# A streaming encoder trunk on one core: the feed-forward and the odd projection with all tokens in Strassen products

## The chip, the cores and the metric

One core of one Trainium2 chip. The metric is the device time of one execution in microseconds. The kernel before took 3689.0 us, the median of three runs (3682.94 to 3695.1).

## The reference, cut to what matters

Two layers over 1152 tokens: 1024 of a prompt and 8 sequences of 16. Each layer is a mixer and a feed-forward, each behind an RMSNorm whose result is scaled and shifted by a conditioning vector (one for the prompt, one for each short sequence):

```python
h = rms_norm(x, norm_mix_w[layer]) * (1.0 + sc_m) + sh_m
# layer 1: mix = hgrn2(h @ w_in_c) @ w_out_c          w_in_c (1024, 4096)
x = x + g_m * mix
h = rms_norm(x, norm_ffn_w[layer]) * (1.0 + sc_f) + sh_f
x = x + g_f * ((jax.nn.silu(h @ w_gate[layer]) * (h @ w_up[layer])) @ w_down[layer])
# w_gate, w_up (1024, 2816), w_down (2816, 1024)
```

Everything is float32.

## The kernel before

x is kept transposed in `g.xT`: feature on the partitions (8 tiles of 128), 1152 tokens along the row. A float32 product is made of three products in a shorter format (fp32r): weight and token operand are both split into a high part (a cast) and a low part (the difference), and high x high, low x high and high x low are added in PSUM.

The two feed-forwards (`ffn`, called for layers 0 and 1) and the projection of the odd layer (`project_gates`) share the class `Mixed`. It works in groups of two output tiles: gate and up of 128 hidden features in the feed-forward (22 groups), query and gate or forget and value of one head in the odd projection (16 groups; groups 4 to 11 are the forget ones). The two output tiles, and the two halves of the 1024 input features (`HALF` = 4 tiles of 128 each), make a 2 x 2 block matrix of weights A11, A12, A21, A22.

The tokens are in three chunks of `CH` = 384. Two chunks are a second 2 x 2 block matrix, and the 2 x 2 product is made with seven block products instead of eight (Strassen's scheme in Winograd's form): P1 to P7 with the sums S1 to S4 of weights and the differences T1 to T4 of tokens. Each is `product`, 4 k x 3 matmuls of 384 columns. The third chunk (`far`: 256 tokens of the prompt and the 128 of the sequences, and ten columns with the shifts, 394 in all) is multiplied plainly: 2 outputs x 8 k x 3. A group is thus 84 matmuls of 384 columns and 48 of 394. The order on TensorE is written out in `pe_group`.

Each engine has its own order by hand, and they meet at semaphores. SyncE loads the weights of the next group into `g.raw`. ScalarE makes the high parts of the weights (`high`), copies partial results from PSUM (`take_p1`, `take_u2`, `take_u3`) and does the activations. GpSimd makes the sums and all low parts of the weights (`low`). VectorE adds the products together (`add_c11`, `add_c12`, `take2`), multiplies by the RMSNorm factor `rstd` (`weigh1`) and adds the shifts. High and low weights have four slots each (`SLOTS`).

At the beginning of a phase the token operands are made beside the first group (`act_first`, `dve_first`, `pe_first`): the direct parts B11, B21, B22 and the far chunk are split, the differences T1 to T4 are built and split, and the sums of squares become `rstd`.

After its groups the feed-forward multiplies by `w_down`, its input read back from DRAM (`g.hidden`) in parts of 2, 4, 4, 4, 4 and 4 tiles (`parts`), 8 output tiles for each part, 3 chunks of 384. `add_tile` adds each result to x.

Of the kernel before, what the change touches and what calls it, by code (L numbers as in the profile page):

```python
# [112 lines left out]
def prologue(nc, g, A):  # L113
# [6 lines left out]
    with Phase(nc, "pro") as ph:  # L120
# [69 lines left out]
        def _(pool):  # L190
# [45 lines left out]
            then(nc.gpsimd.memset(g.level_mask[:, :, :], 0.0))  # L236
            for i, h in enumerate((8, 4, 2, 1)):
                v = g.level_mask[:, i, :].rearrange("p (m u j) -> p m u j", u=2, j=h)[:, :, 1, :]
                then(nc.gpsimd.memset(v, 1.0))
                keep(v, 0, 1, [[-2 * h, P // (2 * h)], [0, h]])  # L240
                keep(v, h - 1, -1, [[2 * h, P // (2 * h)], [0, h]])
            then(nc.gpsimd.tensor_copy(g.level_mask[:, 4, :], g.ident[:, :]))
# [486 lines left out]
def project_gates(nc, g, weights):  # L729
# [17 lines left out]
    with Phase(nc, "in_c") as ph:  # L747
        first_out, room = ph.sb("out", [P, T]), ph.sb("out_room", [P, HALF * CH])
        out = (first_out[:, :], room[:, 0:T])
        room2 = ph.sb("room2", [P, HALF * CH])  # L750
        m = Mixed(nc, g, ph, 1, 0, n_pairs, out[0], out[1], room[:, :], room2[:, :])
        bias = m.bias
# [8 lines left out]
        near, far_added = (m.near1, m.near2), (m.far1_added, m.far2_added)  # L761
        block = ph.block()

        def room_free(eng, u, j):
            if j and kind(j - 1, u) == FORGET:
                eng.wait_ge(log_done, forgets(j))
            elif j:
                eng.wait_ge(stored[u], 16 * (others(j) if u == 0 else j))

        @block.sync  # L770
        def _(sp):
# [7 lines left out]
            def to_pT(row, ap, signal):  # L779
                sp.dma_start(g.pT[row * P:(row + 1) * P, HALO:HALO + T], ap).then_inc(signal, 16)  # L780
# [5 lines left out]
            def store(j):  # L786
                h = head(j)
                if kind(j, 0) == FORGET:
                    sp.wait_ge(log_done, forgets(j + 1))
                    to_pT(3 * HC + h, log, log_stored)  # L790
                    sp.wait_ge(keys_done, forgets(j + 1))
                    to_pT(h, keys, keys_stored)
# [8 lines left out]
            for j in range(n_pairs):  # L801
# [6 lines left out]
                if j == half + HC + 1:  # L808
                    sp.wait_ge(log_stored, 16 * HC)
                    sp.wait_ge(keys_stored, 16 * HC)  # L810
                    sp.wait_ge(stored[1], 16 * (half + HC))
# [4 lines left out]
            sp.wait_ge(stored[0], 16 * HC)  # L816
            sp.wait_ge(stored[1], 16 * 2 * HC)

        @block.gpsimd
        def _(pool):  # L820
# [38 lines left out]

            def sums_of_pair(j):  # L860
# [9 lines left out]
                elif i == len(LEVELS) + 2:  # L870
                    set_row_half()

            m.pool_first(pool)
            for j in range(1, n_pairs):
                m.pool_group(pool, j, lambda: sums_of_pair(j))

        @block.tensor
        def _(pe):
            m.pe_first(pe)
            for j in range(1, n_pairs):  # L880
# [3 lines left out]
        def _(act):  # L884
            def activate(j, u):
                act.wait_ge(near[u], j + 1)
                act.wait_ge(far_added[u], j + 1)
                f = ACT.Identity if kind(j, u) == VALUE else ACT.Silu
                ins = nc.scalar.activation(out[u][:, 0:TP], out[u][:, 0:TP], f, bias=bias[:, u, 0:1])
                if f == ACT.Silu:  # L890
                    ins = nc.scalar.activation(out[u][:, TP:T], out[u][:, TP:T], f)
                ins.then_inc(act_done[u], 1)

            def add_shift(j):
                act.wait_ge(near[0], j + 1)
                act.wait_ge(far_added[0], j + 1)
                nc.scalar.activation(out[0][:, 0:TP], out[0][:, 0:TP], ACT.Identity, bias=bias[:, 0, 0:1]
                                     ).then_inc(biased, 1)
# [15 lines left out]
            m.act_first(act)  # L914
            for j in range(1, n_pairs):
                i = j - 1
                if j > 1:
                    m.act_ahead(act, j)
                if kind(i, 0) == FORGET:
# [5 lines left out]
                    m.act_second(act, j)  # L925
# [4 lines left out]
                else:  # L930
                    if j == 1:
                        take_u3(0)
                        m.act_second(act, 1)
                        activate(0, 0)
                    else:
                        activate(i, 0)
                        take_u3(i)
                        m.act_second(act, j)
# [2766 lines left out]
HC = 8  # L3705
# [754 lines left out]
```

## Time and profile before

| | us |
|---|---|
| median of the three runs | 3689.0 |
| span of the profiled execution | 3692.1 |
| TensorE busy | 3509.3 (95%) |
| VectorE busy | 2152.4 (58%) |
| GpSimd busy | 1586.5 (43%) |
| ScalarE busy | 1153.1 (31%) |

The page gives no other time of the profiled execution than its span. The three phases that the change touches begin at 1253.4 us (feed-forward of layer 0, to 2068.6), 2068.4 (odd projection, to 2464.4) and 2851 (feed-forward of layer 1, to 3665.6). PE is TensorE, DVE VectorE, ACT ScalarE, POOL GpSimd. "ffn_" and "in_c_" before the name of a tile are the two kinds of phases. L1513 is the matmul of `product`, L1942 that of the down projection, L1448 is `low`, L1599 is `high`.

### The profile page before, as it was taken

To read this page: it belongs to the slowest core of one execution; us is meant where nothing else is said; L and a number is where in the kernel's file an instruction comes from. 1 tells how busy PE (TensorE), PEld (TensorE's weight loads), DVE (VectorE), ACT (ScalarE), POOL (GpSimd) and SP (SyncE) were. 2 spreads that over 40 slices of the span, in tenths; PEclk is the share of its full clock that TensorE was granted. 3 is DMA by queue.
4 is the path that set the end of the run, shared out by engine and by line. 5 is a ranking of instruction groups with operands and counts; after the bars stand their busy time and mean duration, and the time that the engine had idled before them with its cause. 6 is when DMAs were issued, how large, how long until landed. Compare 5 with 4: busy or idle time off the path is not lost. (4 is left out here: it accounts for less than half of the span.)

```text
span 3692.1 us, 69547 instructions
## 1 busy us (share of the span) xinstructions
PE 3509.3 (95%) x29505; PEld 3303.3 (89%) x29505; DVE 2152.4 (58%) x3107; ACT 1153.1 (31%) x1973; POOL 1586.5 (43%) x1261
## 2 busy tenths in 40 slices
PE   8999998998989899999999899989979999999998
PEld 7999976887759899999999899987769899999998
DVE  6443655664884765555544845547766755555446
ACT  3000115653640233333200444535541433332010
POOL 4222222220003377777523378840033677776331
PEclk9999998998999999999999999999989999999999
DMA  7454540102331122222422133333341122223322
GB/s 234 159 187 155 180 140 23 33 23 65 93 95 47 36 66 72 71 70 70 125 88 75 57 124 120 127 125 99 100 150 62 54 72 70 70 70 117 97 86 75
DMA packets 396908, 349.04 MB, mean 95 GB/s; under 512 B 20275, under 2 KB 363857, under 8 KB 391486
## 3 DMA queue, kind: packets, MB, share of 16 engines
q1 hardware_dynamic: 391024, 323.93, 28.1%
q10 hardware_dynamic: 5454, 20.73, 1.4%
q8 instruction: 230, 3.77, 0.4%
q0 software_dynamic: 128, 0.02, 0.2%
q14 instruction: 72, 0.59, 0.1%
HBM read 254.68 MB, written 89.96 MB: 93 GB/s over the span
## 5 line engine op out<-in xcount | busy, mean ns | idle before, releaser
L1513 PE MATMUL ffn_acc<-ffn_BH,ffn_WH 128*128 128x384 f32 x1232 | 417.2, 339 | 24.2 <-DVE ffn_BL L1725 12.6
L1513 PE MATMUL ffn_acc<-ffn_BL,ffn_WH 128*128 128x384 f32 x1232 | 415.5, 337 | 0.0
L1513 PE MATMUL ffn_acc<-ffn_BH,ffn_WL 128*128 128x384 f32 x1232 | 414.9, 337 | 0.0
L1448 POOL TENSOR_TENSOR ffn_WL<-raw,ffn_WH 128x512 fp32r<-128x512 f32 x176 | 283.1, 1610 | 259.4 <-ACT ffn_WH L1599 259.4
L1942 PE MATMUL ffn_acc<-ffn_BH,ffn_WH 128*128 128x384 f32 x1056 | 353.1, 334 | 8.5 <-DVE ffn_BL L2006 4.3
L1942 PE MATMUL ffn_acc<-ffn_BL,ffn_WH 128*128 128x384 f32 x1056 | 352.7, 334 | 0.0
L675 PE MATMUL in_ab_acc<-hH,in_ab_wH 128*128 128x384 f32 (+2 forms) x840 | 287.6, 344 | 3.4 <-ACT hH L518 3.4
L1448 POOL TENSOR_TENSOR ffn_WL<-ffn_S,ffn_WH 128x512 fp32r<-128x512 f32 x176 | 274.6, 1570 | 33.8 <-ACT ffn_WH L1599 33.8
L675 PE MATMUL in_ab_acc<-hL,in_ab_wH 128*128 128x384 f32 (+2 forms) x840 | 282.3, 339 | 1.2 <-DVE hL L536 1.2
L1513 PEld LDWEIGHTS ffn_acc<-ffn_BH,ffn_WH 128*128 128x128 f32 x1232 | 233.0, 189 | 32.0 <-POOL ffn_WL L1448 14.5
L2015 DVE SCALAR_TENSOR_TENSOR xT<-ffn_acc,mod,xT 128x768 f32<-128x768 f32 x96 | 97.6, 1017 | 253.6 <-PE ffn_acc L1942 253.6
L1513 PE MATMUL ffn_acc<-ffn_hH,ffn_WH 128*128 128x394 f32 x704 | 239.7, 341 | 5.2 <-DVE ffn_hL L1757 4.3
L1513 PE MATMUL ffn_acc<-ffn_hH,ffn_WL 128*128 128x394 f32 x704 | 240.6, 342 | 0.0
L1513 PE MATMUL ffn_acc<-ffn_hL,ffn_WH 128*128 128x394 f32 x704 | 240.3, 341 | 0.0
L1942 PE MATMUL ffn_acc<-ffn_BH,ffn_WL 128*128 128x384 f32 x1056 | 239.7, 334 | 0.0
L1513 PEld LDWEIGHTS ffn_acc<-ffn_BH,ffn_WL 128*128 128x128 f32 x1232 | 233.2, 189 | 0.0
L1513 PEld LDWEIGHTS ffn_acc<-ffn_BL,ffn_WH 128*128 128x128 f32 x1232 | 233.1, 189 | 0.0
L1912 POOL CAST ffn_WH<-raw 128x512 fp32r<-128x512 f32 (+1 forms) x96 | 59.4, 619 | 345.8 <-PE ffn_acc L1942 310.1
L1942 PEld LDWEIGHTS ffn_acc<-ffn_BH,ffn_WH 128*128 128x128 f32 x1056 | 198.2, 188 | 9.7 <-DVE ffn_BL L2006 4.9
L1599 ACT CAST ffn_WH<-ffn_S 128x512 fp32r<-128x512 f32 x176 | 109.0, 621 | 303.3 <-POOL ffn_S L1455 137.1
L1942 PEld LDWEIGHTS ffn_acc<-ffn_BL,ffn_WH 128*128 128x128 f32 x1056 | 198.2, 188 | 0.0
L675 PE MATMUL in_ab_acc<-hH,in_ab_wL 128*128 128x384 f32 (+2 forms) x840 | 196.6, 339 | 0.0
(686 smaller groups left out, 8820.6 us busy)
## 6 DMA issues: line engine op xcount, KB each, us to landing
spare<-in_ada_w SPq DMA_DIRECT2D x42, 1024.0 KB, 5.2
hidden<-ffn_up SPq DMA_DIRECT2D x44, 576.0 KB, 2.8
raw<-in_w_gate SPq DMA_DIRECT2D x44, 512.0 KB, 3.8
raw<-in_w_up SPq DMA_DIRECT2D x44, 512.0 KB, 3.9
raw<-in_w_down SPq DMA_DIRECT2D x80, 256.0 KB, 2.7
pT<-in_ab_out ACTq DMA_DIRECT2D x34, 576.0 KB, 3.5
raw<-in_w_in_ab SPq DMA_DIRECT2D x34, 512.0 KB, 4.7
raw<-in_w_in_c SPq DMA_DIRECT2D x32, 512.0 KB, 4.1
```

The costliest lines, as they stand in the source:

```text
L675: return self.nc.tensor.matmul(self.acc[0:rows, u, c, 0:n], w[:, u, k, 0:rows], x[:, k, c * CH:c * CH + n], start=(k == 0 and w is self.wH ...
L1448: self.nc.gpsimd.tensor_tensor(self.WL[:, slot], src, self.WH[:, slot].bitcast(F32), ALU.subtract).then_inc(lo, 1)
L1513: ins = self.nc.tensor.matmul(self.acc[:, bank, 0:n], w[:, slot, k, :], x(low, k), start=start and k == 0 and w is self.WH and low == 0, s ...
L1599: self.nc.scalar.copy(self.WH[:, slot], src).then_inc(hi, 1)
L1912: nc.gpsimd.tensor_copy(hi, w).then_inc(down_hi, 1)
L1942: ins = nc.tensor.matmul(acc[:, pair + c if c < 2 else third, 0:CH], w[:, slot, k, :], x[:, k, chunk(c)], start=k == 0 and w is m.WH and x ...
L2015: stt(xs, acc[:, pair:pair + 2, 0:CH], gate[:, n, 0:1], xs, ALU.mult, ALU.add)
```

## The change

The tokens are laid out anew for `Mixed`. A row has four quarters of 292 columns: 256 tokens of the prompt, 32 tokens of two short sequences, the shifts of these two sequences, the shift of the prompt, and one column of zeros. Two quarters are one block, so that all tokens are in the 2 x 2 matrix and there is no far chunk. A block product accumulates in two banks of PSUM and is 4 k x 3 x 2 matmuls of 292 columns. The first two groups of a phase (`PLAIN`) are made with the eight plain block products, for which only the direct parts are needed; T1, T2, T4 and then T3 are made meanwhile, two k at a time, in rooms of one row. T3 takes the place of B12. The weights go through a ring of three slots in the order of use.

```diff
-SLOTS = 4
+RING = 3
+QTRS, QP, QS_ = 4, TP // 4, NS * LS // 4
+QX = QP + QS_
+QC = QX + 4
...
+        pool.wait_ge(self.b_lo, 4 * (HALF + 1))
+        for i, (out, a, b) in enumerate(((e11, e12, e11), (e12, e22, e12), (e22, e22, e11), (e21, e21, e22))):
+            tt(out, a, b, ALU.subtract).then_inc(self.te_set, 1)
+            pool.wait_ge(self.te_set, i + 1)
+        for i, (slot, e) in enumerate(((T1, e11), (T2, e22), (T4, e21))):
+            self.low_edges(pool, i, slot, e)
...
     def pool_group(self, pool, j, meanwhile=None):
...
-    def product(self, slot, bank, x, start=True, stop=True, n=CH, before=None):
+    def product(self, w, bank, which, start=True, stop=True, before=None):
+        slot = w % RING
         for k in range(HALF):
             if before:
                 before(k)
+            for weights, sides in ((self.WH, (self.BH, self.BL)), (self.WL, (self.BH,))):
+                for side in sides:
+                    for q in range(2):
+                        ins = self.nc.tensor.matmul(
+                            self.acc[:, bank + q, 0:QC], weights[:, slot, k, :], side[:, which, k, q, :],
...
+    def pe_plain(self, pe, j):
+        w, product = first_weight(j), self.product
...
+        pe.wait_ge(self.w_lo, w + 1)
+        if j == 0:
+            product(w, BX, B11, stop=False, before=columns(0))
+            pe.wait_ge(self.w_lo, w + 2)
+            product(w + 1, BX, B21, start=False, before=columns(1)).then_inc(self.x_mm, 1)
+            product(w, BY, B12, stop=False, before=columns(2)).then_inc(self.a11_used, 1)
+            self.token_sums(pe)
+            product(w + 1, BY, B22, start=False, before=columns(3)).then_inc(self.y_mm, 1)
...
+    def act_head(self, act):
...
+        for n in range(3):
+            self.t_high(act, 0, n)
+        self.take_gate(act, 0)
+        act.wait_ge(self.raw1_in, 16)
+        self.high(act, 4, self.A11)
+        self.weigh(act, 2)
+        self.weigh(act, 3)
+        self.high_edges(act, 0, T1, self.samples(0, 0))
+        self.t_high(act, 1, 0)
+        self.high(act, 5, self.A12)
+        act.wait_ge(self.raw2_in, 32)
+        self.t_high(act, 1, 1)
+        self.high(act, 6, self.A21)
+        self.t_high(act, 1, 2)
+        act.wait_ge(self.te_set, 4)
+        nc.scalar.copy(self.edges(self.BH, T2), self.samples(1, 1)).then_inc(self.te_hi, 1)
+        nc.scalar.copy(self.edges(self.BH, T4), self.samples(1, 0)).then_inc(self.te_hi, 1)
...
-    parts = (2, 4, 4, 4, 4, 4)
+    parts = (4, 6, 6, 6)
...
+                for k in range(EARLY):
+                    sp.dma_start(stage_of(k), g.hidden[k * P:(k + 1) * P, :]).then_inc(u_first, 16)
...
         def _(pool):
-            m.pool_first(pool)
-            for j in range(1, N):
+            m.pool_head(pool)
+            m.pool_plain(pool, 1)
+            for j in range(PLAIN, N):
                 m.pool_group(pool, j)
...
-            m.dve_first(dve)
...
+            m.dve_head(dve)
+            m.of_pair(dve, 0)
             m.weigh1(dve, 0)
-            m.take2(dve, 0)
+            m.of_pair(dve, 1)
+            m.weigh2(dve, 0)
             multiply(0)
-            for j in range(1, N):
-                dve.wait_ge(hidden_done, j)
-                m.take_far(dve, j, 0)
+            m.dve_t3(dve)
+            m.weigh1(dve, 1)
+            m.weigh2(dve, 1)
+            multiply(1)
```

`pool_head` begins with the low parts of group 0's weights, with the square of the last row of x and its addition to the sums (ScalarE and TensorE did these), and ends with the part shown; `low_edges` waits for ScalarE's copy of the edge (the samples and shifts of a difference) and makes its low part. `pool_plain(1)` then makes the low parts of group 1, A11 first. `of_pair` makes the differences of two k for T1, T2 and T4: for each, a difference and, after ScalarE's high part (`t_high`), its low part.

The down projection works on four quarters of 288 columns, in parts of 4, 6, 6 and 6 tiles. The first four hidden tiles (`EARLY`) are read back while the last groups run; four tiles of x are parked in DRAM for that (`g.parked`) and fetched back. In the odd projection a result is stored with two DMAs, and the masks of the HGRN stage (`g.level_mask`) are set there and not in the prologue.

## Rows read from the trace of the kernel before

**Rows 1.** The page's busy times: us, share of the span, instructions.

```profile
PE 3509.3 (95%) x29505; PEld 3303.3 (89%) x29505; DVE 2152.4 (58%) x3107; ACT 1153.1 (31%) x1973; POOL 1586.5 (43%) x1261
```

**Rows 2.** Busy time of each engine by stretch, with instructions and granted clock.

```profile
core 0: us, PE busy (x) PEld busy (x) DVE busy (x) ACT busy (x) POOL busy (x), PEclk, DMA share, GB/s
1253.40:1320.00 66.60, 51.35 (x253) 45.56 (x251) 58.50 (x75) 39.92 (x71) 40.36 (x25) 0.92 0.15 44
1320.00:1789.00 469.00, 469.00 (x2668) 469.00 (x2668) 242.46 (x304) 153.31 (x262) 352.09 (x243) 1.00 0.22 72
1810.00:2060.00 250.00, 250.00 (x1444) 250.00 (x1444) 127.01 (x198) 19.76 (x17) 76.10 (x80) 1.00 0.27 83
1789.00:2068.60 279.60, 275.28 (x1585) 274.36 (x1584) 147.73 (x228) 23.23 (x20) 85.00 (x93) 1.00 0.29 87
2068.40:2130.00 61.60, 47.82 (x226) 43.26 (x225) 54.40 (x71) 41.74 (x72) 35.31 (x23) 0.89 0.26 89
2130.00:2464.40 334.40, 334.40 (x1902) 334.11 (x1900) 165.64 (x217) 149.03 (x223) 267.92 (x208) 1.00 0.35 119
```

**Rows 3.** Line L1942, the down projection: idle us before it, times, until whom.

```profile
  DVE ffn_BL L2006: 9.2, 4
  DVE ffn_S L2021: 4.2, 2
```

**Rows 4.** Timeline of TensorE in the HGRN stage: start, us, how many.

```profile
2547.18 0.87 PE L4142 MATMUL hgrn_bank<-hgrn_sums,hgrn_lf_tok 128*128 128x256 f32 x6
```

**Rows 5.** Groups by line and form, 1400 to 1500 us: busy, mean ns, idle.

```profile
L1998 DVE SCALAR_TENSOR_TENSOR ffn_up<-ffn_up,ffn_bias,ffn_gated 128x1024 f32<-128x1024 f32 x4 | 9.5, 2376 | 0.0
L2000 DVE TENSOR_TENSOR ffn_up<-ffn_up,ffn_gated 128x128 f32<-128x128 f32 x5 | 6.9, 1377 | 0.0
L1814 DVE TENSOR_TENSOR ffn_up<-ffn_up,ffn_bias 128x128 f32<-128x128 f32 x4 | 5.2, 1294 | 0.1
L1804 DVE TENSOR_TENSOR ffn_up<-ffn_up,ffn_rstd 128x768 f32<-128x768 f32 x4 | 3.8, 958 | 0.1
L1801 DVE TENSOR_TENSOR ffn_up<-ffn_up,ffn_acc 128x384 f32<-128x384 f32 x4 | 2.2, 554 | 3.8 <-PE ffn_acc L1513 3.8
...
L1616 ACT COPY ffn_gated<-ffn_acc 128x384 f32<-128x384 f32 x5 | 2.4, 480 | 8.5 <-DVE ffn_up L2000 8.5
L1599 ACT CAST ffn_WH<-raw 128x512 fp32r<-128x512 f32 x17 | 10.5, 620 | 10.7 <-PE ffn_acc L1513 10.7
L1952 ACT ACTIVATE ffn_gated<-ffn_gated,ffn_bias 128x1024 f32<-128x1024 f32 x4 | 4.6, 1154 | 3.6 <-DVE ffn_gated L1794 3.6
...
L1448 POOL TENSOR_TENSOR ffn_WL<-ffn_S,ffn_WH 128x512 fp32r<-128x512 f32 x20 | 30.7, 1546 | 0.0
L1455 POOL TENSOR_TENSOR ffn_S<-raw 128x512 f32<-128x512 f32 x4 | 5.2, 1290 | 0.0
```

**Rows 6.** Timeline of a forget group of the odd projection: ScalarE, GpSimd, VectorE.

```profile
2321.40 1.17 ACT L902 ACTIVATE xT<-xT 128x1152 f32<-128x1152 f32 x1
2322.60 1.17 ACT L904 ACTIVATE xT<-xT 128x1152 f32<-128x1152 f32 x1
2323.67 0.61 ACT L1599 CAST in_c_WH<-raw 128x512 fp32r<-128x512 f32 x1
...
2324.51 2.46 DVE L968 SCALAR_TENSOR_TENSOR xT<-in_c_out,xT 128x1152 f32<-128x1152 f32 x1
```

**Rows 7.** Timeline of VectorE and GpSimd, alone and beside each other.

```profile
45.51 7.17 DVE L536 SCALAR_TENSOR_TENSOR hL<-xT,scale,hH 128x1024 fp32r<-128x1024 f32 x3
46.70 2.92 POOL L548 TENSOR_TENSOR in_ab_out<-xT,scale 128x1024 f32<-128x1024 f32 x1
...
1290.78 2.19 DVE L1738 SCALAR_TENSOR_TENSOR ffn_sq<-xT,scale,ffn_sq 128x384 f32<-128x384 f32 x4
1301.13 1.30 POOL L1448 TENSOR_TENSOR ffn_WL<-raw,ffn_WH 128x512 fp32r<-128x512 f32 x1 [3.30 <-ACT ffn_WH L1599]
```

More of the change, by code:

```diff
@@ new lines, in low_edges, with pool_plain @@
+    def low_edges(self, pool, i, slot, e):
+        pool.wait_ge(self.te_hi, i + 1)
+        self.nc.gpsimd.tensor_tensor(self.edges(self.BL, slot), e, self.edges(self.BH, slot).bitcast(F32), ALU.subtract
+                                     ).then_inc(self.te_lo, 1)
+    def pool_plain(self, pool, j):
+        w = first_weight(j)
+        pool.wait_ge(self.raw1_in, 16 * j)
+        self.low(pool, w, self.A11)
+        self.low(pool, w + 1, self.A12)
+        pool.wait_ge(self.raw2_in, 16 * (j + 1))
+        self.low(pool, w + 2, self.A21)
+        self.low(pool, w + 3, self.A22)
+        self.low_edges(pool, 3, T3, self.samples(0, 1))
@@ L1510, in product @@
                 before(k)
-            for w, lows in ((self.WH, (0, 1)), (self.WL, (0,))):
-                for low in lows:
-                    ins = self.nc.tensor.matmul(self.acc[:, bank, 0:n], w[:, slot, k, :], x(low, k),
-                                                start=start and k == 0 and w is self.WH and low == 0,
-                                                stop=stop and k == HALF - 1 and w is self.WL, skip_group_check=True)
-        return ins
-    def mixed(self, slot, bank, which, **more):
-        return self.product(slot, bank, lambda low, k: (self.BH, self.BL)[low][:, which, k, :], **more)
@@ L1521, in far @@
-    def far(self, slot, bank, half, first, before=None):
-        return self.product(slot, bank, lambda low, k: (self.hH, self.hL)[low][:, half * HALF + k, 0:CH + SHIFTS],
-                            start=first, stop=not first, n=CH + SHIFTS, before=before)
-    def token_sums(self, pe, c):
-        if c == 0 and self.tail:
-            pe.wait_ge(self.sq_done, 1)
-        if c == 2:
-            pe.wait_ge(self.ln_done, 1)
-        parts = (self.g.sumsq, self.sq) if self.tail else (self.g.sumsq,)
-        for x in parts:
-            ins = self.nc.tensor.matmul(self.acc[:, BSUM + c % 2, 0:CH], self.g.ones[:, :], x[:, c * CH:(c + 1) * CH],
-                                        start=x is parts[0], stop=x is parts[-1])
-        ins.then_inc(self.sums_mm, 1)
@@ L1881, in _ @@
                     store(j - 1)
[L1882 to L1883 removed]
+                if j == 3:
+                    park()
+                if j == EARLY + 3:
+                    load_early()
             load_down(0)
             load_down(1)
+            for k in range(EARLY):
+                unpark(k)
             store(N - 1)
```

1079 lines of the change are left out of this document (592 added, 487 removed).

## The prediction, written before the changed kernel had run

> **What bounds the kernel now.** I read the busy times first, to see which engine is full: the matmul engine has work in flight for 95% of the span, and no other engine is above 58% [rows 1]. Next the stretches by stage [rows 2], which show where that 95% is complete and where not. In the body of each feed-forward (469.0 us with 2668 matmuls) and of the odd projection (334.4 us with 1902) the engine never stops, and one matmul costs 175.8 ns from start to start. A group (two output tiles) has 132 of them, 23.2 us. What is not full is the beginning of each of the three phases: from the last matmul of the phase before to 1320.0 us, the 66.6 us hold 51.35 us of matmuls, the clock at 0.92 of full speed. So I count from the ends: the mixed part of the first feed-forward ends at 1789.0; twenty groups of 23.2 us before that is 1325.0; the first two groups took 71.6 us from 1253.4, where two full ones are 46.4. In the odd projection the same count gives 2464.1 - 14 x 23.2 = 2139.3, and 70.9 us. These lost 25 us per phase, and the price of a matmul, are all that the change can move; the down projection runs at 250.0/1444 = 173.1 ns a matmul [rows 2] and loses some 5 us in 279.6, at two waits of its start [rows 3].
>
> **The price of a matmul of 292 columns.** The whole forecast hangs on it. Of the group's 132, 84 have 384 columns and cost 173.3 ns as in the down projection; so the 48 of 394 columns cost (23200 - 84 x 173.3)/48 = 180 ns, more than their ten columns can explain. Their rows lie 396 numbers apart in memory, those of 384 lie 384 apart. The nearest shorter one of the same number format is the 256-column product of the HGRN stage: six in 0.87 us, of which the last is 0.28 long, gives 0.59/5 = 118 ns [rows 4]. Between 118 at 256 and 173.3 at 384, 0.43 ns a column, 292 columns cost 133.8 ns. The new rows are 292 apart, so I add 1.5 ns for what the 394 ones show: 135.3 ns. The ends: 133 (nothing added) and 137.5 (all of the 394s' surplus). For the down projection's 288 columns, evenly spaced, 132.5 ns (131 to 133.5).
> The Trainium skill, "TensorE: Matmul & The Clock Gate", section "Back-to-back issue gap", has columns/2.4 + 2.5 ns; by it the 384s would cost 162.5 ns and the 292s 124.2, the full groups would save 0.79 us each and not 0.47, and the time would fall by some 17 us more than in my sum. The rows give 13 ns and not 2.5 above the bare columns at 384, and 11.6 at 256, so this is no more than a part of the second rival.
>
> **Full groups.** A new one has 7 products x 4 x 3 x 2 quarters = 168 matmuls: 22.73 us against 23.20. There are 20 + 14 + 20 = 54: 54 x 0.47 = **-25.4 us** (-46 at 133 ns, 22.34 us a group; -5 at 137.5).
> Does anything else become late in them? Products now last 24 x 135.3 ns = 3.25 us and the far products, 2.15 us each, are no longer between those that hand a bank over. Feed-forward: the sixth product needs the copy of the first, which overwrites `gated`, which the previous group's multiply must have read. From the end of the previous P4: add 0.55 grown to 0.8, weighing 0.96 grown to 1.4 by 1152 columns, shifts 1.29, multiply 2.38 and 1.38, copy 0.48 grown to 0.7 [rows 5], with the handovers 8.5 us; P6 starts 3 x 3.25 = 9.75 us after. It holds by a microsecond. The weights: a ring of three gives each slot two products, 6.5 us, for the high copy and the low part (0.62 + 1.3 to 1.6 us); VectorE and GpSimd have the time (POOL 352 of 469 us before, with one low part of eight gone). U3's copy waits behind the Silu: P3's end + 0.8 + 1.4 + 0.3 + 1.5 + 0.7, near 5.5 of 6.5 us. Odd projection, eight forget groups: the A12 copy stands in ScalarE's queue behind the two 1.17 us activations [rows 6], and its low part now ends about 9.8 to 10.8 us after P3, where P2 starts at 9.75; and the two 2.45 us logs put the first copy at about 9.7. I take 0.5 us for each forget group: **+4 us** (0 to 12).
>
> **The beginning of a phase.** Two plain groups have 192 matmuls each, 26.0 us, 3.2 us more than a full one. They are there so that the differences can be made beside them; when does the second begin? Time 0 is where the queues start, 3.1 us after the last matmul. VectorE has two scalings of the samples (1.4), 16 splits of 512 columns at 0.68 (four of 384 take 2.19 us, 768 take 0.96 [rows 5, 7]) and 4 edges at 0.44: 12.6 us. GpSimd meanwhile has three low parts of 1.29 and the square and sum of the last row, 1152 columns, 2.9 each. The rows show that such operations exclude each other: beside GpSimd's 1024-column product of 2.92 us, three splits of 1024 columns, near 1.3 us each by the 768-column row, take 7.17 [rows 7]. So the works add: 1.4 + 12.6 + 9.7 = 23.7 us until the fourth operand is split. TensorE follows it, then runs four more products from finished operands and ends group 0 at about 37.5.
> Group 1 cannot begin there. Its first weight, A11, is fifth in GpSimd's order, and ahead of it `pool_head` has three `low_edges`, the last two of which wait for ScalarE's copies at the very end of `act_head`. Those stand behind the high parts of T1, T2 and T4 for all four k, and these behind VectorE's `of_pair(0)`, `weigh1(0)` and `of_pair(1)`. From 23.7: a pair is 12 operations of 0.68, 8.2 us; with the wait for the Exp of rstd and four edge differences of GpSimd between, pair 0 ends at 36, weighing 37.8, pair 1 at 46.5; last edges 47, A11's low part **48 us**. So TensorE idles some 10 us where the differences become ready, and its first 3 to 4 us after that run at the lower clock, 1.7 us more, as after the pauses of before. The first two groups: 3.1 + 48 + 26.0 + 1.7 = 78.8 against 71.6: +7.2, three times **+21.6 us**. Between its ends, the chain 6 us shorter (VectorE hindered less) or 5 us longer, that is +3 to +37. The step into group 2 costs nothing: T3 needs B12's place, free after five products of group 1, and is ready some 8 us after, with P7 seven products away.
>
> **Down projection.** 22 x 8 x 3 x 4 = 2112 matmuls of 288 columns instead of 1584 of 384: 279.8 us against 274.5, +5.3. The waits at its start go: the first four tiles of the hidden layer are split during the last group, under P3 to P4, and the weights of tile 0 are split under P4; 5.0 us each phase. What is late next is VectorE, busy with the last multiply until 9 us into it, while tile 2 wants its bank at 12.8. Sum +0.3, taken as **+1 us** for both (-5 to +8). Parts of 6 instead of 4 save VectorE's additions, which were hidden.
>
> **Rest.** The end of the odd projection: after its last product now 1152 columns are weighed and two stores made, before it was a far part of 384: **+2 us** (1 to 3). The masks leave the beginning of the kernel, where GpSimd was far ahead of TensorE, and are set in groups 14 and 15 of the odd projection, where GpSimd has idle time: 0. Parking four tiles and fetching the early hidden ones are DMAs beside full matmul work with a queue that has room: 0, and to +2 if a store is held up behind `load_early`.
>
> **Sum.** -25.4 + 4 + 21.6 + 1 + 2 = +3.2 us on the execution of 3692.1 us; the page gives no other time than its span, which lies 3.1 us above the median of 3689.0. Forecast: 3689 + 3 = 3692 us.
>
> **Rivals.**
> 1. *The beginning decides against it.* If the chain to A11 takes 53 us instead of 48, and the copy before P6 or the A12 part is late by 0.3 us in every full group (16 us), the time is 3692 + 15 + 16 = 3723. One of them alone, the place in the queues: above 50 us in each phase, the change is slower by more than 0.3%. For it: exclusion of the two engines, rows at 1.6 us where 0.6 would do; against it: the slack of about 1 us counted above.
> 2. *The short matmul is cheap.* If what lies above the bare columns shrinks with them, as 13.3 at 384 and 11.6 at 256 begin to show, and the row spacing costs nothing, 292 costs 132 and 288 130: 10224 x 3.3 ns less 3 phases' covered first group, 31 us, and 11 us: 3650. Against it: the measured 118 at 256 forbids less than 132.
> 3. *The beginning is free.* VectorE finishes the differences within the two plain groups (they need 52 us of matmuls); then the 10 us of idling go: 3692 - 30 = 3662. For it: ScalarE and TensorE have the room; against: the place of `low_edges` in GpSimd's order.
> 4. *Spacing hurts*: 137.5 ns, +20 us: 3712.
>
> **Chances.** Forecast 0.40 (its own range 3680 to 3704), rival 1 0.20, rival 2 0.10, rival 3 0.17, rival 4 0.13. A measurement can tell 0.3%, 11 us, from no change. Faster than 3678: 0.32 (rivals 2 and 3 and the forecast's edge); within: 0.37; slower than 3700: 0.31. Range for 8 in 10: 3662 to 3718.
>
> **What would show it.** Starts of the 292-column matmuls 135 ns apart in mid-phase, and a full group of 22.7 us; a pause of about 10 us with the releaser GpSimd `WL` near 51 us after the last matmul of the phase before, in all three phases; no wait at the start of the down projection, 279.8 us for its body. I am wrong if the matmuls are above 137 or below 133 apart, if the pause is under 5 us, or if waits on ScalarE's copies stand in every group.

## The result, and the profile after

The new kernel takes 3754.5 us (median of 4 runs, 3753.5 to 3756.1) against 3687.9 us (3682.9 to 3695.1): ratio 1.0179, interval 1.0164 to 1.0193. It is slower by 67 us, where I had forecast 3692 us in a range of 3662 to 3718. The profiled execution has a span of 3752.9 us against 3692.1, 60.8 us more. The page's busy line hardly shows it: TensorE is busy for 94% of the span, against 95% [rows 1]:

```profile
PE 3514.0 (94%) x32847; PEld 3311.8 (88%) x32847; DVE 2183.0 (58%) x2659; ACT 1146.3 (31%) x1925; POOL 1515.3 (40%) x1140
```

The windows by stage show it. Columns: busy time (instructions) of each engine, granted clock, DMA share, GB/s. They answer to [rows 2]: beginning and body of the first feed-forward, down projection, beginning of the odd projection, its groups before the forget ones, the forget ones, and the rest.

```profile
1253.60:1320.00 66.40, 47.91 (x293) 46.01 (x293) 47.67 (x56) 34.32 (x59) 25.89 (x21) 0.82 0.14 41
1320.00:1788.00 468.00, 465.35 (x3460) 464.09 (x3458) 277.91 (x232) 157.16 (x258) 346.44 (x224) 1.00 0.27 82
1788.00:2068.20 280.20, 279.35 (x2112) 278.90 (x2112) 130.76 (x131) 20.86 (x18) 80.47 (x62) 1.00 0.29 89
2068.20:2140.00 71.80, 50.42 (x323) 48.56 (x323) 45.59 (x54) 39.25 (x65) 25.56 (x21) 0.83 0.34 93
2140.00:2187.00 47.00, 46.58 (x345) 46.15 (x345) 26.49 (x25) 22.92 (x38) 32.27 (x22) 1.00 0.44 124
2187.00:2424.00 237.00, 208.40 (x1426) 203.78 (x1425) 120.75 (x102) 93.62 (x125) 157.22 (x120) 0.94 0.61 96
2424.00:2522.10 98.10, 90.06 (x656) 89.11 (x654) 40.55 (x40) 36.05 (x57) 72.15 (x69) 0.98 0.43 103
```

The sixth row is the one to look at: in 237 us, which hold the eight forget groups (2195 to 2422 us), TensorE works 208.4 us and its clock is below full, while the DMA engines are busier (0.61 against 0.35 of [rows 2]) and move *less* (96 GB/s against 119). By stages, from the first matmul of each to its last; the odd projection and the HGRN stage are counted from the last matmul of the stage before:

```
us                          before   after
mixed part, feed-forward 0   529.5   527.7
down projection 0            279.6   280.2
odd projection               395.8   453.9   (+58.1)
HGRN stage                   283.7   289.1   (+5.4)
mixed part, feed-forward 1   529.5   526.4
down projection 1            279.4   280.3
everything else              394.6   395.3
```

And the odd projection by groups (starts of its 292-column matmuls, 192 in each of the first two groups and 168 in a full one):

```
us   0    1    2    3    4    5    6    7    8    9    10   11   12   13   14   15
   45.9 28.2 23.5 22.5 22.5 27.3 29.1 29.0 29.1 30.1 30.2 28.8 29.7 22.5 24.3 23.8
```

Groups 5 to 12 are those in which the forget row of the group before is worked on. They are 53 us longer than 8 x 22.54, and that is most of the 61 us by which the span grew. Their waits, 2224 to 2424 us (who <- for whom: us in all, times, longest):

```profile
POOL in_c_WL L1481 <- ACT in_c_WH L1673: 68.5, 19, 9.7
ACT in_c_WH L1673 <- DMA raw<-in_w_in_c: 64.4, 7, 10.3
DVE xT L979 <- ACT in_c_out L905: 44.9, 7, 7.5
DVE in_c_out L1900 <- ACT in_c_out L1803: 35.7, 7, 5.7
PEld in_c_acc L1570 <- POOL in_c_WL L1481: 32.0, 19, 4.4
PE in_c_acc L1570 <- ACT in_c_out L1807: 21.5, 7, 4.2
```

ScalarE waits 9 us per group for a load of weights; its shift (L905), U3's copy (L1807) and the first products come behind. The timeline of one group tells why (start, us, engine, line; SPq is SyncE's queue issuing DMAs; in brackets the idle time before):

```profile
2282.31 2.45 DVE L986 SCALAR_TENSOR_TENSOR xT<-in_c_out,xT 128x1152 f32<-128x1152 f32 x1
2284.78 0.37 SPq L774 DMA_DIRECT2D pT<-xT  x1
2285.19 0.51 SPq L775 DMA_DIRECT2D pT<-xT  x1
2285.74 0.92 SPq L774 DMA_DIRECT2D pT<-xT  x1
2286.71 0.58 SPq L775 DMA_DIRECT2D pT<-xT  x1
2287.33 1.30 SPq L774 DMA_DIRECT2D pT<-in_c_out  x1
2288.68 0.94 SPq L775 DMA_DIRECT2D pT<-in_c_out  x1
2289.66 1.01 SPq L1470 DMA_DIRECT2D raw<-in_w_in_c  x1
2292.90 1.97 SPq L1475 DMA_DIRECT2D raw<-in_w_in_c  x1
...
2313.86 0.37 SPq L774 DMA_DIRECT2D pT<-xT  x1
```

It is a round. The logs are ready (2284.8); six stores are issued in 4.9 us; the load of the next A11 stands behind them on SyncE; it is used at 2300.9, 11.2 us after its issue; ScalarE copies A11, and only then shifts the forget row, whose size, Exp, Ln and two products end at 2313.9. One turn takes 29.1 us, whatever TensorE could do, and each late turn makes the next one late. In the kernel before the same order stood, but a load landed in 4.1 us (median). These are its DMA lines for 2200 to 2400 us, then those of the new kernel (packets by size; queue: packets, MB, share of 16 engines; KB each, median us to landing):

```profile
DMA packets 21296, 23.87 MB, mean 119 GB/s; under 512 B 672, under 2 KB 18080, under 8 KB 21280
q1 hardware_dynamic: 21280, 23.66, 34.5%
raw<-in_w_in_c SPq DMA_DIRECT2D x17, 512.0 KB, 4.1
pT<-in_c_out_room SPq DMA_DIRECT2D x8, 576.0 KB, 3.6
```

```profile
DMA packets 34637, 18.73 MB, mean 94 GB/s; under 512 B 10560, under 2 KB 34624, under 8 KB 34624
q1 hardware_dynamic: 34624, 18.55, 60.2%
raw<-in_w_in_c SPq DMA_DIRECT2D x14, 512.0 KB, 10.3
pT<-in_c_out SPq DMA_DIRECT2D x7, 512.0 KB, 11.7
pT<-in_c_out SPq DMA_DIRECT2D x7, 64.0 KB, 11.4
```

A result used to be stored as 128 whole rows. Now its columns lie in four quarters, so that a store has 512 pieces of 1024 bytes and 512 of 128 bytes. Over the 200 us a packet takes 0.345 x 16 x 200/21280 = 52 ns of one DMA engine before and 0.602 x 16 x 200/34624 = 56 ns after, though its mean size fell from 1.11 to 0.54 KB. It would be wrong to read a fixed price per piece out of that, for the mean hides two things: the sizes, and what goes on around a piece. The first line below is the first store of a burst (2286 to 2287 us, pieces of 1024 bytes and nothing else), the second line its second store (2288 to 2290 us, the same pieces), the third a store of whole rows in the kernel before (2284 to 2285 us):

```profile
DMA packets 352, 0.36 MB, mean 360 GB/s; under 512 B 0, under 2 KB 352, under 8 KB 352
DMA packets 266, 0.27 MB, mean 136 GB/s; under 512 B 0, under 2 KB 266, under 8 KB 266
DMA packets 89, 0.41 MB, mean 410 GB/s; under 512 B 0, under 2 KB 0, under 8 KB 89
```

Read packet by packet from the same traces, a piece has a price that goes with its size as long as its store runs by itself: 13 ns for 128 bytes, 27 for 512, 47 to 51 for 1024, against 178 for a whole row of 4608. In each of the first seven forget bursts the first store keeps that price (49 ns for 1024 bytes), but in the second the same pieces take 112 to 134 ns and in the third 130 to 158, and the load behind them is slowed too (its pieces of 512 bytes take 44 ns in the mean of the 200 us, against 30 in the kernel before). A cut store that stands alone, as in the groups before and after, lands in about 4 to 5 us, and groups 3, 4 and 13, beside such stores, take 22.5 us. What costs here is three cut stores one behind the other. With whole pieces the same three stores keep 165 ns for 4096 bytes from the first to the last. Why the second and third become slow, no run shows.

### The profile page after: what moved, and what is told of

It reads as the page before. It is cut to its first block and busy times, and to the rows that moved or that the text cites. A ratio compares the mean times of both kernels' runs of the same rounds, so it can differ in the third digit from the quotient of the medians.

```text
span 3752.9 us, 75543 instructions
## 1 busy us (share of the span) xinstructions
PE 3514.0 (94%) x32847; PEld 3311.8 (88%) x32847; DVE 2183.0 (58%) x2659; ACT 1146.3 (31%) x1925; POOL 1515.3 (40%) x1140
## 5 line engine op out<-in xcount | busy, mean ns | idle before, releaser
L1570 PE MATMUL ffn_acc<-ffn_BH,ffn_WH 128*128 128x292 f32 x2496 | 545.6, 300 | 42.5 <-POOL ffn_WL L1481 20.6
L1570 PE MATMUL ffn_acc<-ffn_BL,ffn_WH 128*128 128x292 f32 x2496 | 543.0, 299 | 0.0
L1570 PE MATMUL ffn_acc<-ffn_BH,ffn_WL 128*128 128x292 f32 x2496 | 540.0, 298 | 0.0
L1570 PEld LDWEIGHTS ffn_acc<-ffn_BH,ffn_WL 128*128 128x128 f32 x2496 | 406.4, 190 | 0.0
L1570 PE MATMUL in_c_acc<-in_c_BH,in_c_WH 128*128 128x292 f32 x912 | 207.7, 310 | 58.4 <-POOL in_c_WL L1481 26.4
L2106 PE MATMUL ffn_acc<-ffn_BH,ffn_WH 128*128 128x288 f32 x1408 | 244.5, 296 | 2.1 <-POOL ffn_WL L2077 2.1
L2106 PE MATMUL ffn_acc<-ffn_BH,ffn_WL 128*128 128x288 f32 x1408 | 243.0, 294 | 0.0
L2106 PE MATMUL ffn_acc<-ffn_BL,ffn_WH 128*128 128x288 f32 x1408 | 241.8, 294 | 0.0
L2106 PEld LDWEIGHTS ffn_acc<-ffn_BH,ffn_WL 128*128 128x128 f32 x1408 | 204.7, 188 | 0.0
L1570 PE MATMUL in_c_acc<-in_c_BL,in_c_WH 128*128 128x292 f32 x912 | 204.1, 306 | 0.0
L1570 PE MATMUL in_c_acc<-in_c_BH,in_c_WL 128*128 128x292 f32 x912 | 202.6, 304 | 0.0
```

Of the source, the lines that this page charges most:

```text
L1570: ins = self.nc.tensor.matmul(self.acc[:, bank + q, 0:QC], weights[:, slot, k, :], side[:, which, k, q, :], start=start and k == 0 and wei ...
L2106: ins = nc.tensor.matmul(acc[:, b + q, 0:QX], w[:, k, :], x[:, q, :], start=k == 0 and w is wH and x is uH, stop=k == kt - 1 and w is wL)
```

## The experiments

All were timed in three rounds beside the kernel before; the ratios are to it. Its own median lay between 3688.9 and 3693.0 us in these rounds, so a difference of a few us between two changed kernels is better taken from the ratios and the groups. In the first four one thing of the new kernel is changed.

**Pieces of 512 bytes for the samples.**

```diff
-    sp.dma_start(quarters(to[:, HALO + TP:HALO + T]), samples(ap)).then_inc(signal, 16)
+    sp.dma_start(to[:, HALO + TP:HALO + T], ap[:, 0, 0:P]).then_inc(signal, 16)
```

> The new kernel, but the second of the two stores that each result of the odd projection needs (its sample columns, four pieces of 128 bytes per row) is written from 128 neighbouring columns: the same bytes and as many DMAs, one piece of 512 bytes per row. (The samples then hold wrong numbers.) Loop theory: in a forget group the store waits for the logs, the load of A11 stands behind the store on SyncE, takes 11 us to land because small pieces fill the DMA engines, and ScalarE waits for it ahead of the forget row's shift, from which the logs come: the round is 29.1 us and replaces the 22.54 of TensorE in eight groups. With a landing of 4 to 5 us the round is about 22.5, so the groups fall to 22.5 to 23.5: 3754 - 45 = 3709. Rival, the computing of the forget row itself (shift, Exp, Ln, two products of 2.45 us) is too long for a 22.5 us group: 3754 unchanged. Rival, the time that SyncE needs to issue six DMAs: 3750.

Measured 3739.5 us, 1.0124 (1.0107 to 1.0141). Forget groups take 26.3 to 28.9 us; the load still lands some 10 us after its issue (2283.0 to 2293.2 in one group), and one turn is 27.2 us. The direction fits, a third of the size: I had blamed the 128-byte pieces and left the 1024-byte ones, which still take 87 to 145 ns in the second and third store of a burst.

**The load ahead of the stores.**

```diff
     m.load1(sp, j, columns(j, 0))
+    if j > half + 1:
+        store(j - 2)
     m.load2(sp, j, columns(j, 1))
```

> The new kernel, but from the first forget group on SyncE issues the load of the next group's first weights ahead of the stores of the group before, not behind them; the pieces stay small. Loop theory: the load no longer waits for the logs, the round is opened, the forget groups fall to about 22.7: 3754 - 48 = 3706; the A11 landing falls under 6 us because no store is in flight ahead of it. Rival, small pieces slow all transfers whatever the order: most of the loss stays, 3740. Rival, computing too long: 3754.

Measured 3804.2 us, 1.0302 (1.0285 to 1.0319), 50 us *slower* than the new kernel; forget groups of 31.4 to 33.3 us, and the two groups behind them 36.4 and 36.6, which is about half of what was lost. The loads do land in 5.7 us (median), but the stores now in 8.5 to 12.4, and a second round appears, which I had not counted: U3's copy (L1810) overwrites the value result and waits for that store's landing. Waits, 2200 to 2400 us:

```profile
ACT in_c_out L1810 <- DMA pT<-in_c_out: 40.5, 5, 8.8
PE in_c_acc L1573 <- ACT in_c_out L1810: 35.7, 5, 7.9
```

**The forget row's shift ahead of the copy of A11.**

```diff
-    if j > PLAIN:
+    if j > PLAIN and kind(i, 0) != FORGET:
         m.ahead1(act, j)
     ...
         take_u3(i)
+        m.ahead1(act, j)
         softplus(i)
```

> The new kernel, but in ScalarE's order of a forget group the shift of the forget row and the copy of U3 stand ahead of the copy of A11 (which waits for the load), not behind it. Loads and stores are as in the new kernel. Loop theory: the landing leaves the round, which becomes logs, stores, logs by TensorE's own pace; the forget groups fall to 22.6 to 23.5 and the load is issued earlier by itself: 3754 - 46 = 3708. Rival, the late landing alone delays the first product of each group (its weights come 11 us after the issue): gain under 15 us, 3740. Rival, computing too long: 3754.

Measured 3748.7 us, 1.0153 (1.0136 to 1.0170). The groups take 26.4 to 29.6 us. The landing left the first round, as meant; U3's copy and the A12 copy took its place (one group's wait for `DMA pT<-in_c_out` ended at 2324.8, 12.5 us after the issue at 2312.3). So neither reordering opens it: the slow transfers themselves have to go. My expectation of one round only was wrong.

**The second group's weights ahead of the edges**, at the beginning of each phase. GpSimd's three `low_edges` move behind the third of the four weights of group 1:

```diff
         self.low(pool, w + 2, self.A21)
+        self.later()          # the three low_edges of pool_head
         self.low(pool, w + 3, self.A22)
```

> The new kernel, but in GpSimd's order at the beginning of each phase the low parts of the second group's first three weights stand ahead of the three low parts of the edges of T1, T2 and T4. Theory of the prediction's step on the beginning: TensorE idles 11.0 us before the second group only because these edges are queued ahead of A11's low part, though A11's high part is there 10 us earlier; now the second group begins right behind the first, 3 x (9 to 12) us less: 3754 - 30 = 3724. Rival, VectorE's chain of differences decides anyway (the second group would then wait for the place of its third tile, which the differences hold): 3 us per phase, 3745.

Measured 3749.2 us, 1.0154 (1.0137 to 1.0171): 5 us below the new kernel (9 by the two ratios), not 30. The mixed parts of the two feed-forwards give 11.4 and 8.9 us as expected, but the odd projection goes from 446.9 to 461.8: its first two groups gain 4 us and its forget groups, at 29.9 to 31.7, lose more. Its loads land in 10.9 us (median, 2140 to 2480 us) where the new kernel's land in 9.3, and ScalarE waits up to 12.1 us for one. Why this start makes the transfers slower still is not settled; that the gain was eaten by the round is shown by the kernel with rows and weights below.

**Stores of whole pieces**, as many DMAs and bytes, in the new kernel; columns land in wrong places:

```diff
-    sp.dma_start(quarters(to[:, HALO:HALO + TP]), prompts(ap)).then_inc(signal, 16)
-    sp.dma_start(quarters(to[:, HALO + TP:HALO + T]), samples(ap)).then_inc(signal, 16)
+    flat = ap.rearrange("p q c -> p (q c)")
+    sp.dma_start(to[:, HALO:HALO + TP], flat[:, 0:TP]).then_inc(signal, 16)
+    sp.dma_start(to[:, HALO + TP:HALO + T], flat[:, TP:T]).then_inc(signal, 16)
```

> The new kernel, with as many stores and bytes in the odd projection, but each store takes its columns as they lie next to each other: per row one piece of 4096 bytes and one of 512, where the new kernel has four of 1024 and four of 128 (the numbers in that half of the projection's results are then in wrong columns). Counting pieces: a forget group of the new kernel moves 3 x 1024 pieces in stores and 2048 in loads, here 768 and 2048; its transfers keep the 16 DMA engines busy for 0.66 x 16 x 29.1 = 307 us against 134 us in the kernel before, though it moves fewer bytes. Piece theory (a piece costs about 50 ns of one DMA engine, small or not; the 512-byte test removed only 1152 of the 2304 extra pieces): the load of A11 lands 5 to 6 us after its issue, and the round of logs, stores, load, A11's copy, shift, logs falls under 22.5: forget groups 22.6 to 23.2, the time 3754 - 48 = 3706. Rival, the order on the queues and not the pieces sets the landing: forget groups stay above 26, 3735 to 3750.

Measured 3717.8 us, 1.0080 (1.0062 to 1.0099). Landing and DMA share are those of the kernel before or better (2200 to 2400 us):

```profile
q1 hardware_dynamic: 22841, 20.84, 31.8%
raw<-in_w_in_c SPq DMA_DIRECT2D x15, 512.0 KB, 4.1
pT<-in_c_out SPq DMA_DIRECT2D x7, 512.0 KB, 3.7
```

The eight forget groups take 204.3 us instead of 233.4: 29 of the 53 us come back with nothing but the shape of the transfers changed, and no engine's computing (the span fell by 38; the other 9 lie outside the odd projection's groups, most of them, 5, in the stages ahead of the first feed-forward, which no edit touches). The groups still take 24.7 to 26.3 us: the other 24 us have another cause. The 50 ns for any piece in the expectation is the mean over the sizes, not a price of each; that the shape decides is shown, the fixed price is not.

**Row order.** VectorE and ScalarE write logs, keys (and value) in the order of the memory rows, and each is stored with one DMA:

```diff
-    stt(quarters(log), tokens(out[0]), -1.0, tokens(out[0]), ALU.mult, ALU.max).then_inc(abs_done, 1)
+    for v, to in zip((prompts(out[0]), samples(out[0])), as_quarters(log)):
+        ins = stt(to, v, -1.0, v, ALU.mult, ALU.max)
+    ins.then_inc(abs_done, 1)
     ...
-    to_pT(3 * HC + h, quarters(log), log_stored)
+    row_to_pT(3 * HC + h, log, log_stored)
```

> The new kernel, but VectorE writes the logs and the keys in the order of the memory rows (prompts, then samples; three operations become two each, of 1024 and 128 columns), and each is stored with one DMA of whole rows. The value result keeps its small pieces: 1280 pieces of stores per forget group instead of 3072. Piece theory: most of the loss is gone, but the value's 1024 pieces still stand right ahead of the load: groups 23 to 25, 3715. Rival, two more VectorE operations on a round that computing sets: slower than the new kernel, 3760.

> As the kernel with log and key rows, and the value result is written by ScalarE's activation into a place of its own in row order too (one activation of 1024 columns, one copy of 128), and stored with one DMA; the copy of U3 then waits for that activation and no longer for a store's landing. 384 pieces of stores per forget group, as in the kernel before. Piece theory: forget groups at TensorE's pace, 22.6 to 23: 3754 - 50 = 3704. Rival, computing (the round of shift, Exp, Ln and two products) decides: above 3735.

Measured 3735.5 us, 1.0122 (1.0100 to 1.0143) with logs and keys alone, and 3727.5 us, 1.0101 (1.0084 to 1.0118) with all three. Forget groups 24.5 to 28.6, then 24.2 to 26.4: ordered by the number of pieces, both above what I expected. The second cause is seen in TensorE's timeline of the second of these kernels, where the second product of a group begins late, behind GpSimd's low part of its weight:

```profile
2292.93 0.43 PE L1591 MATMUL in_c_acc<-in_c_BH,in_c_WL 128*128 128x292 f32 x2
2295.37 0.54 PE L1591 MATMUL in_c_acc<-in_c_BH,in_c_WH 128*128 128x292 f32 x2 [2.01 <-POOL in_c_WL L1502]
```

**Both together**, all rows and the weights ahead of the edges:

> As the kernel with all rows, and GpSimd's order at the beginning of each phase as in the test where the second group's first weights stand ahead of the edges. There the two feed-forwards gained 11.4 and 8.9 us and the odd projection lost 15 because its forget groups went from 29 to 31 us. If the round of stores is what took that, it is gone with the pieces and the odd projection gains about 9 as the others: 3704 - 29 = 3675, below the kernel before. Rival, the second group's early start pushes work into the forget groups whatever the stores: 3690.

Measured 3699.2 us, 1.0030 (1.0021 to 1.0040; 3691 to 3703 in ten runs), 28 below the rows alone. All three phases now gain by the early weights: forget groups are 24.2 to 25.7, no longer made longer by it. The sum fails by what the rows alone had left, the second cause.

**The A12 copy ahead of Exp and Ln.**

```diff
         take_u3(i)
+        m.ahead2(act, j)
         softplus(i)
-        m.ahead2(act, j)
```

> As the kernel with rows and weights, but in ScalarE's order of a forget group the copy of A12 stands ahead of the Exp and Ln of the forget row, not behind them. There a forget group takes 25.1 us, 2.6 over TensorE's 22.54, in two stalls: about 2.1 us before the second product (A12's low part late) in most groups, or 0.9 there and 1.2 before the fourth (P1's copy, which waits for the logs to free its place). Theory, two limits one behind the other: the first stall goes and the copy of P1, which comes some 12 us after the group's start where 9.75 is wanted, takes most of its place: groups 24.3 to 25, 3 to 6 us in all, 3694. Rival, A12 is the whole of it: groups 22.6, 20 us, 3679.

Measured 3704.1 us, 1.0039 (1.0025 to 1.0054): no better. The interval overlaps that of the kernel before this edit, but the eight groups of the profiled executions take 208.2 us against 201.0, each 25.0 to 27.3. The stall before the second product goes in most groups and one before the fourth (P6, the first use of P1's copy) takes its place and more:

```profile
2310.76 0.43 PE L1591 MATMUL in_c_acc<-in_c_BH,in_c_WL 128*128 128x292 f32 x2
2314.12 0.51 PE L1591 MATMUL in_c_acc<-in_c_BH,in_c_WH 128*128 128x292 f32 x2 [2.93 <-ACT in_c_out L1820]
```

L1820 is the copy of P1, which waits for the logs to free its place. Two limits one behind the other, as expected, but with no gain left at all.

**The forget row out of the way.** The shift writes the row into a place of its own, P1's copy waits for the shift (`biased`, no longer `log_done`) and stands ahead of the keys' Exp; VectorE's split operations become one each again:

```diff
-    nc.scalar.activation(prompts(out[0]), prompts(out[0]), ACT.Identity, bias=bias[0]).then_inc(biased, 1)
+    act.wait_ge(*((parked, 16 * KD) if j == half else (log_done, forgets(j))))
+    to = as_quarters(row)
+    nc.scalar.activation(to[0], prompts(out[0]), ACT.Identity, bias=bias[0])
+    nc.scalar.copy(to[1], samples(out[0])).then_inc(biased, 1)
```

> As the kernel with A12 first, and the forget row leaves the accumulating tile at once: ScalarE's shift writes it in row order into a place of its own (1024 and 128 columns), VectorE's three operations on it read 1152 neighbouring columns each, and P1's copy waits for that shift and not for the logs; it stands ahead of the keys' Exp and the value's activation. Theory: both limits gone, forget groups 22.6 to 23.0, 8 x 2.4 = 19 us below the kernel with rows and weights: 3699 - 19 = 3680, below the kernel before. Rival, the load of A11 (28 us of waits of ScalarE in eight groups) is then late: 3690.

Measured 3689.1 us, 0.9994 (0.9983 to 1.0004), no different from the kernel before. Groups 22.8 to 25.8: P1's stall is gone; what stalls remain, 0.5 to 1.9 us, all end with GpSimd's low parts. Which of the things changed together gave the 17 us is not separated.

**Masks last**, and the first result's store ahead of the second parking (not printed).

```diff
     self.low(pool, w, self.A11)
-    if meanwhile:
-        meanwhile()
     pool.wait_ge(self.raw2_in, 16 * (j + 1))
     ...
     self.low(pool, w + 6, self.A22)
+    if meanwhile:
+        meanwhile()
```

> As the kernel with the forget row out, and GpSimd sets the masks at the end of a group's low parts, not between the first and the second (groups 14 and 15 of the new kernel take 24.3 and 23.8 us, 1.7 and 1.3 over the others; the forget groups have four mask operations there too), and the first result's store is issued ahead of the second parking (5.7 us stall before the third group in the kernel with rows and weights). Theory: 3 us of the masks and 3 to 5 of the stall: 3680 - 7 = 3673. Rival, TensorE's last groups are late for their last product's work and the store's landing does not depend on the parking: 3680.

Measured **3673.3 us, 0.9960 (0.9946 to 0.9973)**: 81 us below the new kernel, and below the one before. The groups of the odd projection from the fourth on:

```
22.5 22.5 22.5 22.5 22.5 23.2 22.5 22.6 22.6 22.5 22.5 22.5 22.4
```

```profile
2187.00:2424.00 237.00, 236.57 (x1763) 236.29 (x1762) 145.26 (x123) 117.95 (x174) 195.84 (x161) 1.00 0.42 125
```

The masks' part is right, and larger than the 3 us expected: four mask operations between two low parts had also held up the forget groups, which give back 10 us (190.9 to 181.2), the last groups 4. The store ahead of the parking did nothing: the stall before the third group is 5.3 us with it and without. There the rival holds.

**The small pieces put back** into that kernel, and with them six stores for three results where it has three:

```diff
-    as_quarters = lambda flat: (quarters(flat[:, 0:TP]), quarters(flat[:, TP:T]))
+    as_quarters = lambda flat: (prompts(quarters(flat)), samples(quarters(flat)))
-    sp.dma_start(g.pT[row * P:(row + 1) * P, HALO:HALO + T], ap).then_inc(signal, 16)
+    to_pT(row, quarters(ap), signal)
```

> As the kernel with masks last, all of whose groups from the fourth on run at TensorE's pace, but the forget row, logs, keys and value lie in the tile's own column order again and are stored in the new kernel's pieces (four of 1024 and four of 128 bytes per row, two DMAs per result). No engine's computing changes but the order of columns, so this puts back the stores alone. Piece theory: a load of A11 lands 9 to 11 us after its issue, and the round of logs, stores (4.9 us to issue six), load, A11's copy, shift, size, Exp, Ln, logs becomes some 26 us: forget groups 25.5 to 27.5, 3673 + 8 x 4 = 3705 (3697 to 3715). Rival, small pieces only hurt because computing had no slack left: with computing relieved the forget groups stay under 23, 3673 to 3677.

Measured 3726.8 us, 1.0103 (1.0086 to 1.0119): 54 us (53 by the ratios and in the forget groups), more than the 32 expected; forget groups 28.5 to 30.6. The rival falls: computing had slack, and the cut stores still cost all 53. Part of that may be their number: from the first store's issue to the load's it is 4.2 us here (2294.8 to 2299.0) and 1.8 with three stores (2297.0 to 2298.8). The kernel with whole pieces issues six as well, in 5.0 us, and its load lands in 4.1; but no run has six whole stores beside computing with slack. The two kernels side by side, masks last and then pieces again, 2200 to 2400 us:

```profile
q1 hardware_dynamic: 26594, 26.07, 42.9%
raw<-in_w_in_c SPq DMA_DIRECT2D x18, 512.0 KB, 5.9
```

```profile
q1 hardware_dynamic: 36736, 19.73, 64.2%
pT<-xT SPq DMA_DIRECT2D x21, 512.0 KB, 8.2
raw<-in_w_in_c SPq DMA_DIRECT2D x14, 512.0 KB, 11.2
pT<-xT SPq DMA_DIRECT2D x21, 64.0 KB, 9.6
```

## Why the prediction was wrong, point by point

- **Price of a matmul: right.** 135.3 ns forecast, 134.2 measured (a full group 22.54 us / 168), inside the ends of 133 and 137.5. 54 groups x 0.66 = -36 us where I had -25.4. The rule of the Trainium skill, columns at 2.4 GHz and 2.5 ns, "TensorE: Matmul & The Clock Gate", section "Back-to-back issue gap", which the page gives for a matmul by itself, would give 124.2 ns; the trace does not agree at 292 columns either (134.2), and the estimate from measured rows [rows 4] came near. (Its interpolation gives 133.6 where I wrote 133.8.) Rivals 2 and 4 fall.
- **The beginning of a phase: right.** A11 was forecast 48 us after the queues start, the second group began at 48.3 in the first feed-forward. First two groups forecast 78.8 us after the last matmul before, measured 79.6, 81.1 and 78.7; I had asked for +21.6 us and it was +25. The pause was 11.0 us in the odd projection, released by GpSimd's `WL` (10 forecast). Moving the weights ahead of the edges took 9 to 11 us off a phase, so the place of `low_edges` in the queue is shown as its cause. Rivals 1 and 3 fall. "The step into group 2 costs nothing" was off: groups 2 and 3 of the feed-forwards take 24.6 and 23.5 to 23.7 us, 3 us per phase.
- **Down projection: right.** +0.6 and +0.9 us measured, +1 for both forecast; its waits of 5 us [rows 3] are gone.
- **Rest.** The end of the odd projection was forecast at +2; the pause before the HGRN stage grew by 3.4 us (7.7 to 11.1), the stage with it by 5.4. "The masks: 0" failed: groups 14 and 15 take 1.8 and 1.3 us more than the others.
- **Odd projection, eight forget groups, +4 us (0 to 12): the step that failed.** It came to +53. Its computing half was named in the prediction (A12's copy behind the activations, P1's copy behind the logs) but sized at 0.5 us a group where it is 2 to 3: with whole pieces eight groups keep 24 us over TensorE's pace. I had let the logs run at the 2.45 us of [rows 6] and counted from the start of P3, and gave GpSimd and VectorE no time for each other's work and for the masks between; moving the masks alone gave 10 us of it back.
- **The DMAs put at 0: the larger half of that step.** Pieces of a transfer were in none of my terms; I counted a store as one DMA, saw a queue at 0.35 share with room, and stopped. The whole-piece test puts it at 29 us, the pieces put back into a kernel without the other causes at 53 (the same eight groups, 234.0 against 181.2 us). Where it comes from is in `to_pT`: rows of 4608 bytes become eight pieces.

The two halves don't add simply, since each sits in a round where only the longest path counts. Taking the pieces out of the new kernel gives 29 us, putting them into one without the computing's waits costs all 53: the slower of two rounds decides, and with the pieces in, the computing's waits lie beside the landing.

The Trainium skill, "DMA: Bandwidth & Descriptors", section "Why small descriptors are slow (HBM only)", gives about three cycles for each packet on top of its 32-byte beats; worked out from that, an estimate, 1024 bytes take 35 cycles and 128 bytes 7, five to one. The trace agrees in kind for stores that run by themselves: 48 against 13 ns, near four to one. For a store behind another cut one it does not agree: there 1024 bytes take 112 to 158 ns. Counted by the group, the kernel with the pieces put back uses 0.642 x 3200/6.9 = 298 us of DMA engine for 5300 packets where the one with masks last uses 0.429 x 3200/8.9 = 154 us for 3000. At the first store's price the 1536 pieces of 1024 bytes and the 1536 of 128 would take 94 us (an estimate); at their means in that trace, 105 and 27 ns, they take some 200.

## What to carry to other kernels

When a layout changes, count the contiguous pieces of every DMA that touches it, and look which of these DMAs follow one another without a pause. Here a cut store alone landed in about 4 to 5 us and did no harm, and three in a row took 8 to 12 us each from the second on; a DMA share with room did not tell of it beforehand. Look for rounds that pass through a transfer's landing (result, store, load behind it on the same queue, the in-order engine that waits for the load, the result again): a round costs nothing while it is shorter than a group, and everything above it in every group. Where such a round is late, changing an order moves the wait to the next place, as three reorderings here did (the load ahead of the stores, the shift ahead of A11's copy, A12's copy ahead of Exp and Ln); shorten the transfer first, then the computing, then the order.

## What the runs showed of the hardware

- A DMA packet's time depends on its size and on what went before. By itself: 13 ns for 128 bytes, 27 for 512, 47 to 51 for 1024, 178 for 4608. In the second and third cut store of a burst 1024 bytes took 112 to 158 ns, and the rate fell from 360 to 136 GB/s; three stores of whole pieces in a row kept theirs (165 ns for 4096 bytes). A store of 64 KB that stands behind others lands no sooner than theirs of 512 KB (11.4 and 11.7 us); alone it needs 4.5 to 5.5.
- SyncE's own time to issue a DMA grows behind others: 0.37 us for the first store of the new kernel's burst, 1.30 for the fifth; in the last kernel the second load of a group takes 1.5 to 3.5 us to issue, where 0.38 is usual with whole rows.
- Even a pause of 3 us has an echo: in the kernel with A12's copy first, pairs of 292-column matmuls last 0.43 us before a stall of 2.9 us and for the most part in the first 1.0 us after it, then 0.69 us each until 4.0 us after it, 0.49 us from pair to pair, which is 292 columns at the lower of the two levels (1.2 GHz), and 0.43 again. In the new kernel the windows show a granted clock of 0.94 in the forget groups.
- VectorE's sums and products of 1152 columns with two tensor operands took 1.36 us wherever no operation of GpSimd's ran beside them. Beside one they took anything from 1.36 to 2.49 us. It went by the operation: the size of the forget row, which reads one tensor as both operands, took 1.36 to 1.47 us beside GpSimd, and the two operations of the logs, which read two different ones, 2.42 to 2.46 in all cases but one (1.35). The weighing by `rstd`, which does so as well, took 1.36 us in some places beside GpSimd and up to 2.49 in others. An estimate for a critical chain is safe only with the longer figure where GpSimd's work falls beside an operation that reads two different tensors.
